# Loading the next head's projection weights inside the current head's scan

**Trace summary.** The page is one execution under the profiler, slowest core; times in us unless marked ns, Lnnn a source line. Parts: engine busy times, 40 slices in busy tenths (PEclk is TensorE's granted clock), DMA queues, the critical chain, the costliest instruction groups (busy, mean ns, idle before and its releaser), DMA issues.

```text
span 3704.8 us, 46554 instructions; the slowest of 8 cores (3671.5 to 3704.8 us)
## 1 busy us (share of the span) xinstructions
PE 2501.8 (68%) x14751; PEld 1370.2 (37%) x14751; DVE 1368.1 (37%) x3318; ACT 1238.3 (33%) x2422; POOL 6.9 (0%) x34
## 2 busy tenths in 40 slices
PE   3221926691926691926692936693999999989889
PEld 0111614351514351514361524361444444444444
DVE  1331256362155361157361167361223223233232
ACT  2241266431256431254431255431222222222221
POOL 0000000000000000000000000000000000000000
PEclk8555958796958795968895968896999999999999
DMA  7454223234223323223323221324432422423422
GB/s 239 130 180 126 75 75 103 103 99 125 74 85 98 113 92 116 74 85 97 121 83 118 75 90 42 121 86 153 142 103 97 165 97 103 165 87 112 165 82 89
DMA packets 195677, 406.53 MB, mean 110 GB/s; under 512 B 31848, under 2 KB 113512, under 8 KB 181100
## 3 DMA queue, kind: packets, MB, share of 16 engines
q1 hardware_dynamic: 195440, 403.56, 33.2%
HBM read 350.00 MB, written 53.53 MB: 109 GB/s over the span
## 4 chain that ended last, share of the span: by engine, by line
PE 55%; DMA 17%; DVE 12%; ACT 7%; issue 7%; SPq 1%; DVEq 1%; ACTq 0%; POOL 0%; POOLq 0%
PE bank L204 55%; DMA s_aTb<-aT_scr 3%; DVE s_acc L204 3%; DVE s_sc L204 3%; ACT s_junk L204 3%; DMA s_aTb<-w_in 2%; DMA s_wst<-w_ada 2%; DMA s_cw<-conv_w 2%; DVE s_hacc L204 1%; DMA s_xt<-x 1%; DVE s_PT L204 1%; DMA s_wst<-w_ffn_in 1%; DMA s_wfi<-wfi_scr 1%; ACT s_Cb L204 1%; ACT s_stg L204 1%
## 5 line engine op out<-in xcount | busy, mean ns | idle before, releaser
L204 PE MATMUL bank<-s_a2T,s_wfi 128*128 128x512 bf16 x2816 | 623.5, 385 | 66.5 <-DMA s_wfi<-wfi_scr 65.2
L204 PE MATMUL bank<-s_aTb,s_wqk 128*128 128x512 bf16 (+1 forms) x1152 | 248.9, 375 | 285.3 <-DMA s_aTb<-aT_scr 285.3
L204 PEld LDWEIGHTS bank<-s_a2T,s_wfi 128*128 128x128 bf16 x2816 | 278.4, 99 | 409.1 <-issue 87.6
L204 PE MATMUL bank<-s_wogg,s_aTb 128*128 128x512 bf16 (+1 forms) x2048 | 353.6, 326 | 22.0 <-DMA s_aTb<-aT_scr 22.0
L204 DVE SCALAR_TENSOR_TENSOR s_hidT<-bank,s_fbias,s_sg 128x512 bf16<-128x512 f32 x176 | 132.1, 751 | 538.0 <-PE bank L204 475.7
L204 PE MATMUL bank<-s_wfo,s_hidT 128*128 128x512 bf16 x1408 | 308.6, 379 | 0.0
L204 ACT ACTIVATE s_sg<-bank,s_fbias 128x512 f32<-128x512 f32 x176 | 121.0, 687 | 456.8 <-PE bank L204 456.7
L204 PEld LDWEIGHTS bank<-s_aTb,s_wqk 128*128 128x128 bf16 x1152 | 113.7, 99 | 407.7 <-issue 297.3
L204 PEld LDWEIGHTS bank<-s_wogg,s_aTb 128*128 128x128 bf16 x2048 | 199.0, 98 | 158.8 <-issue 26.7
L204 ACT ACTIVATE s_Cb<-bank 128x514 bf16<-128x514 f32 x264 | 158.1, 599 | 229.3 <-PE bank L204 228.5
L204 PE MATMUL bank<-s_ident,s_qkT 128*128 128x128 bf16 x528 | 71.4, 255 | 222.8 <-DVE s_dg L204 188.4
(11 more groups left out here) (136 smaller groups left out, 3124.9 us busy)
## 6 DMA issues: line engine op xcount, KB each, us to landing
s_aTb<-aT_scr SPq DMA_DIRECT2D x96, 1024.0 KB, 5.7
s_wfi<-wfi_scr SPq DMA_DIRECT2D x176, 512.0 KB, 3.7
s_aTb<-w_in SPq DMA_DIRECT2D x28, 1024.0 KB, 6.9
s_wst<-w_ada SPq DMA_DIRECT2D x12, 2048.0 KB, 22.7
s_wst<-w_ffn_in SPq DMA_DIRECT2D x44, 512.0 KB, 4.5
s_xt<-x SPq DMA_DIRECT2D x32, 512.0 KB, 5.6
s_x<-x SPq DMA_DIRECT2D x32, 512.0 KB, 8.9
y<-s_ost SPq DMA_DIRECT2D x32, 512.0 KB, 2.7
```

What stands on the lines that cost most here:

```text
L204: ins = getattr(h, fn[0])(*fn[1], **fn[2])
```

**Old kernel.**

| | before |
|---|---|
| lowest time measured | 3699.32 us |
| profiled execution, its own time | 3706.77 us |
| its span (slowest core) | 3704.8 us |
| TensorE matmul busy | 2501.8 us (68%) |
| VectorE busy | 1368.1 us (37%) |
| ScalarE busy | 1238.3 us (33%) |
| chain that ended last | PE 55%, DMA 17%, DVE 12%, ACT 7%, issue 7% |

**Computes.**

```python
a = _modulate(x, norm_mix, shift, scale)            # SEQ 4096 (+ 256 context tokens), D_MODEL 1024
p = jnp.split(a @ w_in, split_at, axis=-1)          # pool u | q | k | v | o | gate | gate | 16 gate columns
qk = jax.nn.silu(_short_conv(concat(q, k), conv_w, conv_b))
...
def step(carry, inp):                               # one chunk of 128 positions, per head and direction
    ...
    num = einsum('bhts,bhsv->bhtv', S, vc) + sa[..., None] * einsum('bhtd,bhdv->bhtv', qc, C0)
    h = num / jnp.maximum(jnp.abs(den), jnp.exp(-m))[..., None]
    C_new = s0 * C0 + einsum('bhsd,bhsv->bhdv', kc * ws, vc)
...
y = sigmoid(p[5]) * pool_out + sigmoid(p[6]) * readout(h_f + flip(h_b), p[4])
x = x + g1 * (y @ w_out)
x = x + g2 * _swiglu(_modulate(x, ...), w_ffn_in, w_ffn_out)
```

**Patch.** The weight tiles move out of the per-head scope: `wqk` and `wv` get two buffers each, `wu` and `wogg` one. Only head 0 still loads its `wqk` and `wv` at its start (four loads). Everything else is loaded in the scan loop, one load every third step from step 2, each converted by VectorE two steps later: this head's `wu` and `wogg` (four loads), then the next head's `wqk` and `wv` (four, not in head 3). The staging buffers stay the two `aTb`.

```diff
+            wqk2 = [... un(f"wqk{i}"), [128, 8, 512], BF16 ... for i in range(2)]
+            wv2 = [... un(f"wv{i}"), [128, 8, 256 + 16], BF16 ... for i in range(2)]
+            wu = ...; wogg = ...
...
-                    load_cols(wqk, 0, 1024 + 256 * hd, 256, Bwqk)
-                    load_cols(wqk, 256, 2048 + 256 * hd, 256, Bwqk)
-                    load_cols(wv, 0, 3072 + 256 * hd, 256, Bwv)
-                    load_cols(wv, 256, 7168, 16, Bwv)
-                    load_cols(wu, 0, 256 * hd, 256, Bwu)
-                    load_cols(wogg, 0, 4096 + 256 * hd, 256, Bwogg)
-                    load_cols(wogg, 256, 5120 + 256 * hd, 256, Bwogg)
-                    load_cols(wogg, 512, 6144 + 256 * hd, 256, Bwogg)
+                    if hd == 0:
+                        load_cols(wqk, 0, 1024 + 256 * hd, 256, Bwqk)
+                        load_cols(wqk, 256, 2048 + 256 * hd, 256, Bwqk)
+                        load_cols(wv, 0, 3072 + 256 * hd, 256, Bwv)
+                        load_cols(wv, 256, 7168, 16, Bwv)
+                    nwqk, nwv = wqk2[(hd + 1) % 2], wv2[(hd + 1) % 2]
+                    bg_loads = [(wu, 0, 256 * hd, 256, Bwu), (wogg, 0, 4096 + 256 * hd, 256, Bwogg),
+                                (wogg, 256, 5120 + 256 * hd, 256, Bwogg), (wogg, 512, 6144 + 256 * hd, 256, Bwogg)]
+                    if hd < 3:
+                        bg_loads += [(nwqk, 0, ...), (nwqk, 256, ...), (nwv, 0, ...), (nwv, 256, 7168, 16, nBwv)]
...
+                        bg_a = {2 + 3 * n_: ld for n_, ld in enumerate(bg_loads)}
+                        bg_c = {4 + 3 * n_: (n_, ld) for n_, ld in enumerate(bg_loads)}
                         for t in range(NCH + 3):
                             if t in pw_sched_a:
                                 pw_a(pw_sched_a[t])
+                            if t in bg_a:
+                                dst_, dcol_, col0_, ncol_, Bd_ = bg_a[t]
+                                s_ = ((t - 2) // 3) % 2
+                                P.dma("sp", lambda h: h.dma_start(
+                                    out=wst[s_][:, :, 0:ncol_],
+                                    in_=w_in[:, col0_:col0_ + ncol_].rearrange("(k p) c -> p k c", p=128)),
+                                    dwst[s_], writes=[Bwst[s_]])
+                            if t in bg_c:
+                                n_, (dst_, dcol_, col0_, ncol_, Bd_) = bg_c[t]
+                                s_ = n_ % 2
+                                copy_op("dve", dst_[:, :, dcol_:dcol_ + ncol_], wst[s_][:, :, 0:ncol_], [Bwst[s_]], [Bd_])
                             run(K2, 0, t - 1)
```

More of the change, by code:

```diff
@@ L528, in build_program @@
             ByT = bufs(8)
+            p1st = ExitStack()
+            wqk2 = [p1st.enter_context(nc.sbuf_tensor(un(f"wqk{i}"), [128, 8, 512], BF16)) for i in range(2)]
+            wv2 = [p1st.enter_context(nc.sbuf_tensor(un(f"wv{i}"), [128, 8, 256 + 16], BF16)) for i in range(2)]
+            wu = p1st.enter_context(nc.sbuf_tensor(un("wu"), [128, 8, 256], BF16))
+            wogg = p1st.enter_context(nc.sbuf_tensor(un("wogg"), [128, 8, 768], BF16))
+            Bwqk2, Bwv2 = bufs(2), bufs(2)
+            Bwu, Bwogg = Buf(), Buf()
             for hd in range(4):
@@ L539, in build_program @@
                     dwst = daT
[L540 to L544, removed]
+                    wqk, wv = wqk2[hd % 2], wv2[hd % 2]
+                    Bwqk, Bwv = Bwqk2[hd % 2], Bwv2[hd % 2]
                     wi = [0]
@@ L553, in load_cols @@
                         copy_op(evac_eng(), dst[:, :, dcol:dcol + ncol], wst[s][:, :, 0:ncol], [Bwst[s]], [Bdst])
-                    load_cols(wqk, 0, 1024 + 256 * hd, 256, Bwqk)
-                    load_cols(wqk, 256, 2048 + 256 * hd, 256, Bwqk)
-                    load_cols(wv, 0, 3072 + 256 * hd, 256, Bwv)
-                    load_cols(wv, 256, 7168, 16, Bwv)
-                    load_cols(wu, 0, 256 * hd, 256, Bwu)
-                    load_cols(wogg, 0, 4096 + 256 * hd, 256, Bwogg)
-                    load_cols(wogg, 256, 5120 + 256 * hd, 256, Bwogg)
-                    load_cols(wogg, 512, 6144 + 256 * hd, 256, Bwogg)
+                    if hd == 0:
[4 more added lines that the diff above has]
+                    nwqk, nwv = wqk2[(hd + 1) % 2], wv2[(hd + 1) % 2]
+                    nBwqk, nBwv = Bwqk2[(hd + 1) % 2], Bwv2[(hd + 1) % 2]
+                    bg_loads = [(wu, 0, 256 * hd, 256, Bwu), (wogg, 0, 4096 + 256 * hd, 256, Bwogg),
+                                (wogg, 256, 5120 + 256 * hd, 256, Bwogg), (wogg, 512, 6144 + 256 * hd, 256, Bwogg)]
+                    if hd < 3:
+                        bg_loads += [(nwqk, 0, 1024 + 256 * (hd + 1), 256, nBwqk), (nwqk, 256, 2048 + 256 * (hd + 1), 256, nBwqk),
+                                     (nwv, 0, 3072 + 256 * (hd + 1), 256, nBwv), (nwv, 256, 7168, 16, nBwv)]
                     stage(f"w1_{hd}")
@@ L1077, in build_program @@
                 stage(f"h_{hd}")
+            p1st.close()
             with ExitStack() as st:
```

**Outcome.** New time over old: 0.9736, so faster.

| | before | after |
|---|---|---|
| time, kernel by kernel on the same chips | ratio after/before 0.9736, 95% interval 0.9709 to 0.9762 | |
| lowest time measured | 3699.32 us | 3602.32 us |
| profiled execution, its own time | 3706.77 us | 3602.91 us |
| its span (slowest core) | 3704.8 us | 3601.4 us |
| chain that ended last, share of DMA | 17% | 15% |

The ratio compares only executions in which no die ran at a lowered clock; the medians over all executions (3789.78 us before, 3622.6 after) contain such ones and differ by more. On 3703 us, the mean of the lowest and the profiled time before, the ratio is 98 us less.

The account below looks back on a forecast made before the run. No compute engine was taken to bound the kernel where the change acts, but one in-order transfer queue at heads' starts. Gain 113 us less cost 29 us gave -84 from about 3703: 3619 us, range 3595 to 3650 (8 in 10).

Parts of the forecast that it names:

- mechanism: At each head's start TensorE stands idle while one queue works through transfers in order; the change takes weight loads off this path.
- The gain at the starts: Heads' starts: weight loads leave the queue and small loads run faster, 113 us gained.
- The stretch ahead of the small loads: First weight load to first small load: 86 us saved over heads 1 to 3, 18 us in head 0.
- The small loads and the first activation block: Heads' starts: the first small load, without the queue ahead, gains 3 us for each of three heads, 9 us.
- The cost in the scans: Scans of all heads: 28 conversions on VectorE plus extra traffic, 29 us lost.
- Sixteen copies in heads 0 and 1: Scans where ScalarE has the feed-forward pieces: 0.5 us per copy on VectorE, 8 us.
- Twelve copies in heads 2 and 3: Scans where VectorE converts the pieces itself: the full 1.23 us per copy, 15 us.
- The added transfers: Start of each scan: extra traffic may delay the first piece by 1.5 us a head, 6 us.
- The way to the other side: Scans: every copy costs 2.5 us, 70 us in all, leaving -43, 3660 us; within 2% had chance 0.32.

**Why the prediction was right in its mechanism and too low in its gain.**

**The cause.** The kernel is faster because eight weight loads a head (four in head 0) no longer stand in the transfer queue between the last store of one head and the small loads and the first activation block of the next. That is time in which TensorE has nothing to do: the four starts fell from 264 to 147 us. With these loads put back at the starts and everything else of the change kept, the starts took 267 us and the kernel 1.0066 of the time before (1.0024 to 1.0107). So no gain is left without the moved loads.

**The gain at the starts.** The prediction took the time from a head's first weight load to its first small load, 29.8 us in head 1 and about 28 in the next two, 18 us in head 0 where four loads stay, and 9 us for small loads that run faster with no weights ahead of them: 113 us. Measured were 117: 20 us in head 0 and 31 to 33 in each of the others. The mechanism was right, and the closeness of the sum is partly luck, since its two terms missed in opposite directions. The stretch ahead of the small loads gave 97 us and not 104: the 29.8 us were read on one core, while the median of the eight is 26.8, and in head 0 it shrank by 15.8 us and not 18. The small loads and the first activation block gave 20 us and not 9: the first small load alone landed in 3.3 us instead of 7.3 in head 1, and head 0 gained there too.

Why so much time stood there can be read from the chain of waits. With eight loads and two staging buffers, head 1 had three transfers one behind the other ahead of its small loads (6.84, 7.17 and 9.33 us), each followed by a conversion (1.92, 1.92 and 1.24 us). With only the four loads of `wqk` and `wv` left there it had one transfer (8.13 us) and one conversion, and the starts took 46 to 48 us. So the four loads that the projection doesn't need were worth about 19 us of the 32; they are also the wider half (1024 of 1808 columns), and the times alone wouldn't tell width from order. The Trainium skill, "DMA: Bandwidth & Descriptors", section "Anatomy of one DMA" (on transfers issued by GpSimd; here SyncE issues them), says that a wait on a semaphore takes place on the issuing sequencer before the transfer is dispatched. The trace agrees: head 1's small loads, which needed no staging buffer, started 29.8 us after the first weight load before the change and right behind the last store after it (841.67 us, the store landing at 838.53 + 3.07).

**The cost in the scans: the term that was mis-sized.** The prediction put 29 us on the scans and they grew by 15.5. It had three parts. The parts are taken apart with a run that kept the added loads in the scans and left the copies out; its scans summed to 762.0 us, against 758.4 before and 773.9 with the change.

- Sixteen copies in heads 0 and 1 were put at 0.5 us each, 8 us. Measured: +1.5 and -0.6 us, 0.9 together (+3.1 and -0.5 against the kernel before). This is the step that failed most: VectorE's slack was read off an ordinary step, 0.54 us. The copies fall in steps in which ScalarE converts a feed-forward piece for 1.91 us, and there VectorE stood idle for 2.88 us of a step of 6.24; a copy of 1.22 us left 1.75 of that, and two copies left 0.41, with the step still 6.24 us long and the two scans where they were (195.9 and 194.3 us against 195.8 and 192.9).
- Twelve copies in heads 2 and 3, where VectorE converts the pieces itself, were put at their full length, 15 us. Measured: 8.6 + 2.7 = 11.3 us (11.8 against the kernel before). The price of a copy was right, the count was not. One of the twelve is narrow and took 0.22 us, and one falls in a step where ScalarE has the piece; the other ten, of 128x2048, stand directly behind a piece of VectorE and cost 1.1 us each, as in a step of head 2 that took 5.41 us before the change and 6.55 after. (Over all heads, the 28 conversions of 1.23 us that the prediction counted were 25 and three narrow ones.) The reason given was right: with the copies on ScalarE these heads went back to 194.6 and 180.8 us (192.3 and 180.7 before the change) and heads 0 and 1, where ScalarE has the pieces, grew by 11.5 and 14.7 us; with the copies one step behind the piece head 2 fell from 200.7 to 194.8.
- The added transfers were put at 6 us. Without the copies the scans were 3.6 us longer in all, which is within the cores' spread.

**The sum.** Forecast were 113 - 29 = 84 us, 3619 us; measured 98 us by the ratio, 3605 us on the same 3703. That is inside the range that was given, but the change of 84 us, 2.3%, lies outside the interval of 2.4 to 2.9%. The scans make up 13.5 us of the miss and the starts 4. That is more than the difference of 14, because the stages are medians of eight cores, which gained 104 us, while the time is that of the slowest core; the readouts moved by 2.8 us up and what follows the heads by 5.2 down, for which no run shows a cause. The way to the other side, that every copy stretches its step by twice its length because the recurrence loses a turn, happened in no run: the dearest copies on VectorE cost 1.55 us, in head 3 as the second of two behind a piece, and moved to ScalarE a wide copy in head 1 cost about 2.1.

**The transfers inside the scans.** The Trainium skill, "DMA: Bandwidth & Descriptors", section "Rules for kernel authors", advises to issue a transfer early and wait for it late so that its fixed part is hidden. The trace agrees: these loads take 7.7 us to land in the median, and on the slowest core the only wait of VectorE for one of them is 13.8 us in head 0's start, none in a scan. What remains visible is the conversion.

**What to carry to other kernels.**

When loads are moved from a stage in which all engines wait into one that computes, the gain is read from the chain, from the first moved load to the first thing that stays behind them; count the rounds of transfer and conversion that the staging buffers force, and what waits behind them on the queue. Read it on several cores, and add what the small transfers behind gain once the queue ahead is empty. The price is the conversion, and it depends on the step where it lands: put it on the engine that is idle while another one does a long piece of work, and never directly behind a long piece on the same engine. Read the idle time from that very step of the timeline, not from an ordinary one.

**What the runs showed of the hardware that was not expected.**

A 128x2048 conversion from float32 to bf16 took 1.22 us on VectorE and 1.89 on ScalarE, yet where it landed mattered more than which engine was faster: on VectorE it cost 0 to 1.1 us a copy, on ScalarE between 0 and 2.1 (14.7 us over seven wide copies and a narrow one). Small loads got faster once the queue ahead of them was empty, but not on every core: the first load of head 1's convolution weights took 3.3 us in the median of the eight cores against 7.3 before, while on the slowest core these loads still took 4.89, 4.65 and 5.21 us with no weights in flight; why is not shown. The granted clock in head 1's scan, a mean of TensorE's two levels of 1.2 and 2.4 GHz, was 0.77 of the upper one before and after, although the idle start ahead of that head's projection had shrunk from 66 to 34 us, in these windows (us, PE, PEld, DVE, ACT, POOL busy, PEclk, DMA share, GB/s), first of the kernel before, then of the one after:

```profile
1060.70:1254.39 193.69, 110.25 (x892) 73.35 (x892) 87.19 (x396) 109.00 (x270) 1.11 (x3) 0.77 0.34 104
```

```profile
1016.57:1207.75 191.18, 109.46 (x892) 73.28 (x892) 95.52 (x404) 108.84 (x270) 1.11 (x3) 0.77 0.48 144
```

VectorE is busier by 8.3 us and the DMA share rose from 0.34 to 0.48, and yet the scan is not longer.
